# RMSNorm beside the output phases and first features, with transposing DMAs in place of TensorE transposes, in a two-layer recurrent decoder trunk

## What was changed

Each tile's norm is put beside other work: in the second output phase of a SwiGLU stage that is followed by a norm, VectorE normalises tile tt-1 after it has added to tile tt; behind a mixer, and at the start, it does so among the first features. The gain is multiplied in at hn, from one row-wide buffer that ScalarE reloads. SyncE then brings hn into hT by eight transposing DMAs for each tile. Token ranges of the SwiGLU features become 448 or 384 wide, and the first group runs its first four features range by range. The final norm also goes beside its output phase. Weights are laid out on the host so that a Wr load has 4 KB in a row for each partition.

```diff
+FTILES = [(0, 448), (448, 448), (896, 448), (1344, 384), (1728, 384)]
+FNEED = [range(0, 4), range(4, 7), range(7, 11), range(11, 14), range(14, 17)]
+
+FORDER = [[(j, s) for s in range(5) for j in range(4)] + [(j, s) for j in range(4, 11) for s in range(5)],
+          [(j, s) for j in range(11) for s in range(5)]]
 STILES = [(0, 512), (512, 512), (1024, 512), (1536, 512), (2048, 64)]
...
-    ffn_w_in = [din("ffn1_w_in", [2, D, 2 * DFF]), din("ffn2_w_in", [2, D, 2 * DFF])]
+    ffn_w_in = [din("ffn1_w_in", [2, 44, 128, D]), din("ffn2_w_in", [2, 44, 128, D])]
...
+        def sp_tr(e, ns, tt):
+
+            it = ns * 17 + tt
+            r = rows(tt)
+            e.wait_ge(nm_d.s, nm_d.n(it, "hn"))
+            if tt == 0 and ns > 0:
+                e.wait_ge(xu.s, X_DONE[ns] - 33)
+            for c in range(8):
+                e.dma_start_transpose(out=hT[:, c, tt * 128:tt * 128 + r], in_=hn[it % 2][0:r, c * 128:(c + 1) * 128]).then_inc(ld_t[it % 2], 16)
...
+            for ns in range(2):
+                for tt in range(NT):
+                    sp_tr(e, ns, tt)
...
+        def ev_wait(e, ns, tt):
+
+            for it in (ns * 17 + tt - 1, ns * 17 + tt):
+                e.wait_ge(ld_t[it % 2], 128 * (it // 2 + 1))
...
+        def pe_ffn(e, fs):
+            ns = NS_OF[fs]
+            for g in range(2):
+                for k, (jl, s) in enumerate(FORDER[g]):
+                    w = W_BASE[("f", fs)] + (g * 11 + jl) * 2
+                    t0, n = FTILES[s]
+                    p = (fs * 2 + g) * 55 + k
+                    bg = 6 - (p % 2) * 2
+                    if g == 0 and jl == 0:
+                        ev_wait(e, ns, FNEED[s][-1])
+                    if s == 0:
+                        w_ready(e, w)
+                    if p >= 2:
+                        e.wait_ge(ff_s.s, ff_s.n(p - 2, "silu"))
...
+        def act_sq(e, ns, tt):
+
+            it = ns * 17 + tt
+            r = rows(tt)
+            k = it % 32
+            if ns == 0:
+                e.wait_ge(ld_x[tt // 4], 16 * len(tiles_of(tt // 4)))
+            else:
+                e.wait_ge(xu.s, X_DONE[ns] - 34 + 2 * tt + 2)
+            if it > 0:
+                e.wait_ge(nm_a.s, nm_a.n(it - 1, "sq"))
+            e.activation(out=junk[0:r, :], in_=X[0:r, tt, :], func=AF.Square, accum_out=ss[0:r, k:k + 1]).then_inc(nm_a.at(it, "sq"), 1)
+            e.wait_ge(nm_a.s, nm_a.n(it, "sq"))
+            if it >= 32:
+                e.wait_ge(nm_d.s, nm_d.n(it - 32, "hn"))
+            e.activation(out=rs[0:r, k:k + 1], in_=ss[0:r, k:k + 1], func=AF.Sqrt, scale=1.0 / D, bias=EPS).then_inc(nm_a.at(it, "rt"), 1)
+
+        def act_gain(e, ns):
+
+            e.wait_ge(nm_d.s, nm_d.n(ns * 17 + 16, "hn"))
+            e.dma_start(out=gain[:], in_=G_ROW[ns + 1].partition_broadcast(128)).then_inc(ld_g, 16)
...
+            if fs < 3:
+                nn = (1, 3, 4)[fs]
+                for tt in range(NT):
+                    act_sq(e, nn, tt)
...
+        def dve_hn(e, ns, tt):
+            it = ns * 17 + tt
+            r = rows(tt)
+            k = it % 32
+            e.wait_ge(nm_a.s, nm_a.n(it, "rt"))
+            e.reciprocal(out=rs[0:r, k:k + 1], in_=rs[0:r, k:k + 1]).then_inc(nm_d.at(it, "rc"), 1)
+            e.wait_ge(nm_d.s, nm_d.n(it, "rc"))
+            if it >= 2:
+                e.wait_ge(ld_t[it % 2], 128 * (it // 2))
+            if tt == 0:
+                e.wait_ge(ld_g, 16 * (ns + 1))
+            e.scalar_tensor_tensor(out=hn[it % 2][0:r, :], in0=X[0:r, tt, :], scalar=rs[0:r, k:k + 1], op0=ALU.mult, in1=gain[0:r, :],
+                                   op1=ALU.mult).then_inc(nm_d.at(it, "hn"), 1)
...
+                    if g == 0 and jl == 0 and fs != 2:
+                        for tt in FNEED[s]:
...
+                    if g == 1 and tt >= 1:
+                        if fs < 3:
+                            dve_hn(e, (1, 3, 4)[fs], tt - 1)
+                        else:
+                            dve_fin(e, tt - 1)
+                if g == 1:
+                    if fs < 3:
+                        dve_hn(e, (1, 3, 4)[fs], 16)
+                    else:
+                        dve_fin(e, 16)
...
+    cols = lambda w, n: np.ascontiguousarray(w.reshape(8, 128, -1, n).transpose(2, 1, 0, 3).reshape(-1, 128, 8 * n))
+    for k in ("ffn1_w_in", "ffn2_w_in"):
+        shared[k] = np.stack([cols(w, 128) for w in shared[k]])
...
```

More of the change, by code:

```diff
@@ L96, in build_program @@
     resetS_d = din("resetS", [128, 512])
-    ab_w_in = din("ab_w_in", [1, D, 3592])
+    ab_w_in = din("ab_w_in", [28, 128, D])
+    ab_w_dt = din("ab_w_dt", [128, 64])
     ab_w_out = din("ab_w_out", [1, D, D])
@@ L100, in build_program @@
     hgrn_norm = din("hgrn_norm", [1, 128])
-    gla_w_in = din("gla_w_in", [1, D, 3088])
+    gla_w_in = din("gla_w_in", [24, 128, D])
+    gla_w_lo = din("gla_w_lo", [128, 128])
     gla_w_gk = din("gla_w_gk", [1, 16, 512])
@@ L146, in build_program @@
         ident = sb("ident_sb", [128, 128], BF16)
-        gcol = sb("gcol", [128, 6, 8])
-        gfin = sb("gfin", [128, D])
+        gain = sb("gain", [128, D])
         ss = sb("ss", [128, 32])
@@ L215, in build_program @@
         ld_wr = [sem("ld_wr%d" % i) for i in range(8)]
+        ld_g = sem("ld_g")
         ld_wo, ld_wgk = sem("ld_wo"), sem("ld_wgk")
@@ L223, in build_program @@
         su_d, su_a = steps("su_d", "lb oml bgk ar tail ct0 ct1"), steps("su_a", "sig ar")
-        nm_a, nm_d, nm_p = steps("nm_a", "sq rt"), steps("nm_d", "rc hn"), steps("nm_p", "t")
-        ev_a, ev_d = steps("ev_a", "c0 c2 c4 c6"), steps("ev_d", "c1 c3 c5 c7")
+        nm_a, nm_d = steps("nm_a", "sq rt"), steps("nm_d", "rc hn")
+        ld_t = [sem("ld_t%d" % i) for i in range(2)]
         ff_g, ff_u, ff_o = steps("ff_g", "m"), steps("ff_u", "m"), steps("ff_o", "m")
@@ L253, in wchunks @@
                             done = (hsP, h) if si == 4 else (hgP, si * 4 + h)
-                            for c0, name in ((h * 128, "q"), (1536 + h * 128, "g"), (512 + h * 128, "f"), (1024 + h * 128, "v")):
-                                out.append((128, ab_w_in[0][:, c0:c0 + 128], done[0], done[0].n(done[1], name)))
+                            for c0, name in ((h, "q"), (12 + h, "g"), (4 + h, "f"), (8 + h, "v")):
+                                out.append((1024, ab_w_in[c0], done[0], done[0].n(done[1], name)))
                         for c in range(8):
                             done = bsP.n(0, "x%d" % c) if si == 4 else mbP.n(si, "x%d" % c)
-                            out.append((128, ab_w_in[0][:, 2560 + c * 128:2688 + c * 128], bsP if si == 4 else mbP, done))
+                            out.append((1024, ab_w_in[20 + c], bsP if si == 4 else mbP, done))
                         for zc in range(4):
                             done = (bsP, bsP.n(0, "z0")) if si == 4 else (mbP, mbP.n(si, "z3"))
-                            out.append((128, ab_w_in[0][:, 2048 + zc * 128:2176 + zc * 128]) + done)
-                        out.append((8, ab_w_in[0][:, 3584:3592]) + ((msP, msP.n(0, "dt")) if si == 4 else (mtP, mtP.n(si * 4 + 3, "dt"))))
+                            out.append((1024, ab_w_in[16 + zc]) + done)
+                        out.append((8, ab_w_dt) + ((msP, msP.n(0, "dt")) if si == 4 else (mtP, mtP.n(si * 4 + 3, "dt"))))
                         out += out_chunks(0, si, ab_w_out[0])
@@ L265, in wchunks @@
                     for si in range(5):
-                        out.append((16, gla_w_in[0][:, 3072:3088], gkP, gkP.n(si, "k")))
+                        out.append((16, gla_w_lo, gkP, gkP.n(si, "k")))
                         for h in range(4):
                             t, it = (gsP, h) if si == 4 else (glP, si * 4 + h)
-                            for c0, name in ((2048 + h * 256, "g0"), (2176 + h * 256, "g1"), (h * 128, "q"), (512 + h * 128, "k"),
-                                             (1024 + h * 256, "v" if si == 4 else "v1"), (1152 + h * 256, "v" if si == 4 else "v1")):
-                                out.append((128, gla_w_in[0][:, c0:c0 + 128], t, t.n(it, name)))
+                            for c0, name in ((16 + h * 2, "g0"), (17 + h * 2, "g1"), (h, "q"), (4 + h, "k"),
+                                             (8 + h * 2, "v" if si == 4 else "v1"), (9 + h * 2, "v" if si == 4 else "v1")):
+                                out.append((1024, gla_w_in[c0], t, t.n(it, name)))
                         out += out_chunks(1, si, gla_w_out[0])
@@ L278, in ffn_chunks @@
             for j in range(22):
-                p = (fs * 22 + j) * 5 + 4
-                out.append((128, w[:, j * 128:(j + 1) * 128], ff_g, p + 1))
-                out.append((128, w[:, DFF + j * 128:DFF + (j + 1) * 128], ff_u, p + 1))
+                p = (fs * 2 + j // 11) * 55 + FORDER[j // 11].index((j % 11, 4))
+                out.append((1024, w[j], ff_g, p + 1))
+                out.append((1024, w[22 + j], ff_u, p + 1))
             return out
@@ L286, in out_chunks @@
```

(191 more changed lines are left out.)

## The computation

```python
def rmsnorm(x, w):
    xf = x.astype(jnp.float32)
    y = xf * lax.rsqrt(jnp.mean(xf * xf, axis=-1, keepdims=True) + EPS)
    return (y * w.astype(jnp.float32)).astype(x.dtype)

def swiglu(x, w_in, w_out):
    gate, up = jnp.split(x @ w_in, 2, axis=-1)
    return (jax.nn.silu(gate) * up) @ w_out

# per layer (D_MODEL = 1024, D_FF = 2816, DEPTH = 2)
x = x + 0.5 * swiglu(rmsnorm(x, norm_ffn1), ffn1_w_in, ffn1_w_out)
h = rmsnorm(x, norm_mix)
# layer 0: HGRN2 heads and Mamba-2 SSD heads side by side; layer 1: gated linear attention
x = x + mixer(h)
x = x + 0.5 * swiglu(rmsnorm(x, norm_ffn2), ffn2_w_in, ffn2_w_out)
# after both layers
y = rmsnorm(x, norm_final)
```

## Where the time went without the edit

| what | value |
|---|---|
| time, median of 3 runs | 5033.31 us (5000.8 to 5277.85) |
| profiled execution | 4973.17 us |
| its span on the slowest core | 4971.6 us |
| PE busy | 3171.1 us (64%) |
| DVE busy | 1538.3 us (31%) |
| ACT busy | 1243.9 us (25%) |
| DMA packets under 512 B | 484736 of 556148 |

### One profiled run, no edit

One profiled execution on the slowest core, in us unless ns is written; L12 is line 12 of the kernel. 1 busy time (PEld: TensorE's weight loads), 2 busy tenths in 40 slices (PEclk: granted clock), 3 DMA queues, 4 the chain that ended last, 5 costly groups with the idle time before them and its releaser, 6 DMA issues.

```text
span 4971.6 us, 52639 instructions; the slowest of 8 cores (4948.8 to 4971.6 us)
## 1 busy us (share of the span) xinstructions
PE 3171.1 (64%) x17524; PEld 1558.6 (31%) x17524; DVE 1538.3 (31%) x2971; ACT 1243.9 (25%) x2686; POOL 445.1 (9%) x539
## 2 busy tenths in 40 slices
PE   1999934344444443344999799994455454239997
PEld 0444422122122222222444344442222222124443
DVE  1222234424334334333222322223322323332224
ACT  2201143233232232223101220114332322241012
POOL 0001001010000110100101000101011110111000
PEclk9999956566566665555999899996666666559998
DMA  7325123043232342554323131404254342753221
GB/s 122 30 18 58 14 18 39 4 43 32 24 29 24 36 26 20 87 104 71 35 37 39 28 30 18 54 3 41 26 56 43 39 44 46 123 104 36 36 29 70
DMA packets 556148, 215.83 MB, mean 43 GB/s; under 512 B 484736, under 2 KB 527632, under 8 KB 555888
## 3 DMA queue, kind: packets, MB, share of 16 engines
q0 software_dynamic: 486784, 158.63, 30.9%
q1 hardware_dynamic: 62576, 53.24, 3.8%
q10 hardware_dynamic: 6528, 0.58, 0.2%
HBM read 344.33 MB, written 26.69 MB: 75 GB/s over the span
## 4 chain that ended last, share of the span: by engine, by line
PE 57%; DVE 16%; ACT 11%; issue 9%; DMA 5%; SPq 2%; DVEq 1%; ACTq 0%; POOL 0%; POOLq 0%
PE ps L467 13%; PE ps L446 13%; PE ps L453 13%; PE ps L475 6%; PE ps L571 3%; DVE aT L1205 2%; ACT Wo L892 2%; PE ps L525 1%; PE ps L627 1%; DVE aT L1285 1%; DMA Wr<-ab_w_in 1%; PE ps L518 1%; ACT hT L869 1%; ACT junk L858 1%; DVE hn L1159 1%
## 5 line engine op out<-in xcount | busy, mean ns | idle before, releaser
L446 PE MATMUL ps<-hT,Wr 128*128 128x512 bf16 (+1 forms) x3520 | 706.8, 344 | 0.0
L453 PE MATMUL ps<-hT,Wr 128*128 128x512 bf16 (+1 forms) x3520 | 703.2, 343 | 0.0
L467 PE MATMUL ps<-Wo,aT 128*128 128x512 bf16 x2992 | 648.0, 379 | 0.0
L1174 DVE TENSOR_TENSOR aT<-sg,ps 128x512 bf16<-128x512 f32 (+1 forms) x440 | 260.0, 594 | 992.7 <-PE ps L453 987.7
L878 ACT ACTIVATE sg<-ps 128x512 f32<-128x512 f32 (+1 forms) x440 | 229.9, 523 | 1339.2 <-PE ps L446 1339.2
L475 PE MATMUL ps<-hT,Wr 128*128 128x512 bf16 (+3 forms) x1480 | 377.9, 426 | 189.6 <-DVE Wo L1219 78.5
L446 PEld LDWEIGHTS ps<-hT,Wr 128*128 128x128 bf16 x3520 | 303.3, 98 | 338.1 <-issue 8.3
L453 PEld LDWEIGHTS ps<-hT,Wr 128*128 128x128 bf16 x3520 | 303.2, 98 | 335.5 <-issue 5.7
L467 PEld LDWEIGHTS ps<-Wo,aT 128*128 128x128 bf16 x2992 | 293.6, 99 | 350.8 <-issue 3.4
L1181 DVE SCALAR_TENSOR_TENSOR X<-ps,X 128x512 f32<-128x512 f32 (+1 forms) x272 | 187.9, 691 | 460.8 <-PE ps L467 460.8
L426 PE MATMUL ps<-ident_sb,hn 128*128 128x128 bf16 (+1 forms) x816 | 96.4, 294 | 314.0 <-DVE hn L1159 207.3
(11 more groups left out here) (269 smaller groups left out, 2986.6 us busy)
## 6 DMA issues: line engine op xcount, KB each, us to landing
Wr<-ffn_w_in POOLq DMA_DIRECT2D x176, 256.0 KB, 5.2
Wr<-ab_w_in POOLq DMA_DIRECT2D x140, 256.0 KB, 6.5
Wr<-gla_w_in POOLq DMA_DIRECT2D x120, 256.0 KB, 5.5
Wo<-ffn_w_out POOLq DMA_DIRECT2D x8, 2816.0 KB, 19.9
Wr<-ab_w_out POOLq DMA_DIRECT2D x40, 256.0 KB, 5.0
Wr<-gla_w_out POOLq DMA_DIRECT2D x40, 256.0 KB, 4.7
X<-xp SPq DMA_DIRECT2D x16, 512.0 KB, 15.2
aT<-gs SPq DMA_DIRECT2D x4, 2048.0 KB, 13.9
```

What stands on the lines that cost most here:

```text
L446: i = e.matmul(PS[bg][:, 0:n], lhsT=Wr[w % 8][:, c, :], rhs=hT[:, c, t0:t0 + n], start=(c == 0), stop=(c == 7))
L453: i = e.matmul(PS[bg + 1][:, 0:n], lhsT=Wr[(w + 1) % 8][:, c, :], rhs=hT[:, c, t0:t0 + n], start=(c == 0), stop=(c == 7))
L467: i = e.matmul(PS[bo][0:r, :], lhsT=aT[:, jl, tt * 128:tt * 128 + r], rhs=Wo[:, jl, dh * 512:(dh + 1) * 512], start=(jl == 0), stop=(jl == ...
L1174: e.tensor_tensor(out=aT[:, jl, t0:t0 + n], in0=sg[p % 2][:, 0:n], in1=PS[5 + (p % 2) * 2][:, 0:n], op=ALU.mult).then_inc(ff_m.at(p, "mul" ...
```

## On the chip

New time over old: 1.0835, so slower.

The kernel became slower: 5435.95 us (median of 3 runs, 5431.81 to 5440.24) against 5033.31 us, a ratio of 1.0835 with a 95% interval of 1.0749 to 1.0921. The profiled execution of the kernel before, 4973.17 us, was quicker than its three timed ones.

A forecast was written before the change was run, and what follows sets the result against it. Gaps between stages, about 450 us, mostly norm, held the gain: output phases save 70 us, final norm 20, weights 30; norms behind mixers lose 6 each. About 5000 us becomes 4900; predicted 4890, range 4660 to 5260.

The forecast's parts named there:

- the estimate for this DMA: SyncE's transposing DMAs, priced like plain loads of 0.82 us: eight take 6.5 us, a norm 111 us.
- VectorE waits for the two hn buffers: Output phases: VectorE waits for the transposes of the tile before last, which set the pace above 4.75 us per tile.
- the quick DMA: Output phase plus norm at 6.5 us a tile: from 141 to about 118 us, three times, 70 us saved.
- the overlap in the first features: Start: features begin near 107, wait for tiles until 189, end level or 6 us worse; norms behind mixers lose 6 each.
- a DMA of under 0.6 us: Gaps between stages: with so quick a transposing DMA nearly every gap closes, giving 4700 us.
- a DMA of 1.3 us: Strongest way to slower: 10.4 us a tile, output phases throttled to 177 us, FFN starts stall, about 5230 us.
- The final norm beside its output phase: End of the kernel, some 29 us of final norm and stores: placing the norm there saves 20 us.
- Wider weight rows: Weight loads in long rows instead of 512-byte pieces: 6.5 us landings and a 33.64 us wait shrink, 30 us taken.
- the new token ranges save nothing: SwiGLU stages: features run back to back with TensorE at its columns, so new token tiles save next to nothing.

## Review

### Why the prediction was wrong

The forecast was 4890 us, faster, with 4660 to 5260 us as the range; 5435.95 was measured.

**The main cause** is the transposing DMA's price. Each holds SyncE's queue for 1.23 us, eight make a token tile, and the 17 tiles of a norm take some 176 us on one queue in order, where the whole norm stage before had cost 54 to 61. With the transposes returned to TensorE and the norms left where the change had put them, the kernel took 4801.94 us. With a plain DMA of the same bytes for each transposing one, which leaves the transposition out and holds the queue for 601 ns, it took 4965.54: about the time of the kernel before, which took 4972.77 to 4979.79 beside it.

**The step that failed first** was the estimate for this DMA. It was taken from plain loads, 0.82 us each, so 6.5 us a tile and 111 us a norm. Measured: 1.23 us each, 10.3 us a tile. What follows from the price, that VectorE waits for the two hn buffers, which the transposes read, and so throttles the output phase, was right: output phase plus norm was put at 118 us for the quick DMA and at 177 for one of 1.3 us, and it ran 173.8 and 173.2 ahead of the mixers.

The Trainium skill's page "VectorE: DVE Perf Modes", section "The three transpose paths", gives 1309 ns for a 128x128 bf16 transpose by DMA; the trace agrees roughly, with 1232 ns of queue time, and shows 2.4 us to landing. The Trainium skill's page "Advanced Engine Details and Errata", section "X-Bar Transpose (TRN2)", states that transposing DMAs are as fast as regular ones. For these 32 KB pieces the runs differ, and the measurement decides: 1232 ns of queue time against 601, landing after 2.4 us against 1.9.

**The second step that failed** was the overlap in the first features, at the start and behind the mixers. The sum let TensorE's features run while the transposes went on, so that the last tile set the end, and each of these groups was to end level or 6 us later. VectorE, though, normalises the next range's tiles behind the products of the last, so the queue is empty while TensorE works and TensorE idles while the queue works. These three groups went from 159 to 314 us each, 465.5 us together, which is as much as the whole loss of 467.1. With VectorE's order alone changed, one range ahead, the groups took 247 us and the kernel 5224.51: the order cost 211 us at this price.

A quick DMA alone would not have made the kernel faster. The prediction had named 4700 us for a DMA of under 0.6 us, and with the plain DMAs of 0.60 us the kernel took 4965.54. Its output phases did shrink as foreseen, but the three groups still took 250 us each, 271 us together above the kernel before. Without these 271 us it would have come to about 4695, an estimate from the stage times.

The prediction had also named 5230 us for a DMA of 1.3 us, close to the 5224.51, but it showed no working for it. Its own terms at that price, 59 us more (177 less 118) for each of three output phases and 66 (177 less 111) for each of three feature groups, would bring 4900 to about 5275. The closeness is in part luck.

**Small terms.** The final norm beside its output phase was put at 20 us; the end after the last matmul went from 29.2 to 7.5 us. Wider weight rows were put at 30 us: the landing fell from 6.5 to 5.0 us, but the mixers' matmuls spanned 1607.5 and 995.5 us before and 1597.9 and 999.3 after, some 6 us in all; no run takes the wider rows alone. That the new token ranges save nothing was right: groups that waited for no tile took 157.25 us before and after.

### What to carry to other kernels

Count what a queue must issue, times what one instruction holds it, before moving work to it; 136 small DMAs for a norm are a stage of their own, and an engine that waits for their buffers passes the wait on to everything it frees. Work put beside other work overlaps only if the program order of every engine between them lets it: look for an engine that starts the next piece only behind the last one's result. Where the same work costs the bottleneck engine 0.61 us a tile, a free queue at 10.3 us is no saving.

### What the runs showed of the hardware

A transposing DMA's time on the queue was the same for two sizes. The last seven of the 64-row tile of the first norm, and then eight of a 128-row tile, of the kernel after (ns, least, median and most):

```profile
L321 SPq DMA_TRANSPOSE hT<-hn x7: 1228/1229/1232, 288.9 to 296.6; - x7
...
L321 SPq DMA_TRANSPOSE hT<-hn x8: 1181/1233/1236, 193.4 to 202.3; - x8
```

Half the bytes hold it 1229 ns, all of them 1233.

Waits also cost after they end. In the kernel after, the granted clock was 0.59 from 110 to 146 us, while TensorE waited (but for the first 2 us), and 0.84 over the next 14 us. The first eight matmuls behind a wait took 3.15 us, where eight of the same kind took 1.51 within the group: half speed, so 1.2 GHz against 2.4. The next eight took 2.01 us, so this wait cost some 2 us more than its own length.

```profile
110.00:146.00 36.00, 2.17 (x12) 0.91 (x10) 4.69 (x7) 0.54 (x1) 0.00 (x0) 0.59 0.10 22
146.00:160.00 14.00, 13.68 (x62) 6.64 (x63) 1.86 (x3) 2.17 (x4) 0.00 (x0) 0.84 0.00 1
```

The columns of these windows are the stretch, its length, busy time and count of PE, PEld, DVE, ACT and POOL, the granted clock, the DMA share and GB/s.
